# Router logits with tokens on partitions, a split row lookup, and b2 products inside the first expert item

**Profiler page.** The page is one execution under the profiler, slowest core; times in us unless marked ns, Lnnn a source line. Parts: engine busy times, 40 slices in busy tenths (PEclk is TensorE's granted clock), DMA queues, the critical chain, the costliest instruction groups (busy, mean ns, idle before and its releaser), DMA issues.

```text
span 1444.2 us, 20829 instructions
## 1 busy us (share of the span) xinstructions
PE 1391.7 (96%) x6775; PEld 1119.3 (78%) x6775; DVE 1249.5 (87%) x1030; ACT 1007.4 (70%) x851; POOL 411.1 (28%) x523
## 2 busy tenths in 40 slices
PE   5999899789999999999999999999999999999996
PEld 4777679468888888888888888888888888888885
DVE  6746653699999999999999999999999999999994
ACT  5765761467777777777777777777777777777773
POOL 6000010323332433333333333333233333332332
PEclk9999999799999999999999999999999999999999
DMA  9223003699999999999999999999999999999981
GB/s 294 89 76 99 31 1 110 212 404 351 375 357 366 371 372 364 368 370 365 364 383 355 370 373 368 375 362 365 362 374 362 363 368 376 362 373 370 369 300 17
DMA packets 136019, 443.56 MB, mean 307 GB/s; under 512 B 16751, under 2 KB 31516, under 8 KB 135996
## 3 DMA queue, kind: packets, MB, share of 16 engines
q1 hardware_dynamic: 120380, 420.13, 78.1%
q0 software_dynamic: 14320, 18.41, 5.5%
q10 hardware_dynamic: 1296, 4.72, 0.8%
HBM read 439.65 MB, written 21.89 MB: 320 GB/s over the span
## 4 chain that ended last, share of the span: by engine, by line
PE 89%; DVE 4%; ACT 4%; issue 1%; DMA 1%; SPq 1%; POOL 1%; POOLq 0%; DVEq 0%; ACTq 0%
PE acc L364 27%; PE acc L365 27%; PE acc L366 26%; PE acc L1575 2%; PE acc L1582 2%; DVE lo L1007 1%; DMA raw<-in_w_in 1%; PE acc L1618 1%; PE acc L1441 1%; ACT prob L845 1%; ACT hi L717 1%; PE acc L1530 1%; PE acc L1427 0%; DVE small L1137 0%; PE acc L1592 0%
## 5 line engine op out<-in xcount | busy, mean ns | idle before, releaser
L717 ACT ACTIVATE hi<-raw 128x2048 fp32r<-128x2048 f32 x398 | 762.8, 1918 | 281.6 <-PE acc L366 278.6
L1007 DVE TENSOR_TENSOR lo<-raw,hi 128x2048 fp32r<-128x2048 f32 x398 | 907.3, 2287 | 59.7 <-ACT hi L717 59.5
L364 PE MATMUL acc<-hi,xt_hi 128*128 128x512 f32 x1024 | 414.0, 404 | 4.0 <-DVE lo L1007 4.0
L365 PE MATMUL acc<-lo,xt_hi 128*128 128x512 f32 x1024 | 401.2, 392 | 0.0
L366 PE MATMUL acc<-hi,xt_lo 128*128 128x512 f32 x1024 | 400.7, 391 | 0.0
L364 PEld LDWEIGHTS acc<-hi,xt_hi 128*128 128x128 f32 x1024 | 192.4, 188 | 51.3 <-issue 8.0
L366 PEld LDWEIGHTS acc<-hi,xt_lo 128*128 128x128 f32 x1024 | 192.2, 188 | 43.9
L365 PEld LDWEIGHTS acc<-lo,xt_hi 128*128 128x128 f32 x1024 | 192.5, 188 | 36.7
L364 PE MATMUL acc<-hi,at_hi 128*128 128x512 f32 x512 | 204.6, 400 | 0.0
L365 PE MATMUL acc<-lo,at_hi 128*128 128x512 f32 x512 | 202.3, 395 | 0.0
L366 PE MATMUL acc<-hi,at_lo 128*128 128x512 f32 x512 | 200.1, 391 | 0.0
(11 more groups left out here) (266 smaller groups left out, 1468.6 us busy)
## 6 DMA issues: line engine op xcount, KB each, us to landing
raw<-in_w SPq DMA_DIRECT2D x384, 1024.0 KB, 7.4
raw<-in_w_in SPq DMA_DIRECT2D x10, 1024.0 KB, 10.5
raw<-in_w_out SPq DMA_DIRECT2D x4, 1024.0 KB, 5.0
b1row<-b_parts POOLq DMA_DIRECT2D x132, 3.0 KB, 4.9
xres<-in_x SPq DMA_DIRECT2D x4, 512.0 KB, 7.7
h_rows<-h ACTq DMA_DIRECT2D x4, 512.0 KB, 2.8
out<-xres ACTq DMA_DIRECT2D x4, 512.0 KB, 10.6
xg<-h_rows,tok_idx POOLq DMA_INDIRECT x34, 6.7
```

The source lines that it names most:

```text
L364: pe.matmul(out_ap, weights[0], moving[0], start=first, stop=False)
L365: pe.matmul(out_ap, weights[0], moving[1], start=False, stop=False)
L717: sc.activation(hi[s][:], raw[slot][:], ACT.Copy).then_inc(hi_ready, 1)
L1007: dve.tensor_tensor(lo[slot][:], raw[slot][:], hi[s][:].bitcast(F32), ALU.subtract).then_inc(lo_vec, 1)
```

**Old kernel.**

| | before |
|---|---|
| median of 3 runs | 1445.66 us |
| profiled execution | 1445.83 us |
| its span | 1444.2 us |
| PE busy | 1391.7 us (96%) |
| DVE busy | 1249.5 us (87%) |
| ACT busy | 1007.4 us (70%) |
| POOL busy | 411.1 us (28%) |
| chain: PE, DVE, ACT | 89%, 4%, 4% |
| mean DMA rate | 307 GB/s |

**Computes.**

```python
h = rms_norm(x, norm1_g)
x = x + concat(rg_lru_group(h), diff_attention_group(h)) @ w_out
x = x + moe_ffn(rms_norm(x, norm2_g), router_w, router_b, w1, b1, w2, b2)

def moe_ffn(h, ...):                       # 512 tokens, d = 1024, 32 experts
    logits = h @ router_w + router_b
    top_val, top_idx = top_k(logits, 4)
    gates = softmax(top_val)
    # every expert e over its own tokens, in blocks of 128:
    hcat = xb @ w1[e] + b1[e]
    gate, up = min(hcat[:, :1024], 7), clip(hcat[:, 1024:], -7, 7)
    y = (gate * sigmoid(1.702 * gate) * (up + 1)) @ w2[e] + b2[e]
    # y times its gate is added to the token's row
```

**Change tried.**

- Logits: the turned h2_t is now the stationary operand and the router weights move, so the result has tokens on partitions. The bias is a product of ones with a row of router_b, in the same accumulation. ScalarE's bias copy and TensorE's turn are gone. Each tile's logits stand between the two chunks of the second half of the next tile's projection. h2 is written, and turned, in two halves.
- choose is cut in two: the choice of experts (choose) and the gates (choose_gates). Those of the last tile come after the first item's row lookup.
- The first item's lookup is split: columns 0 to 7 (token numbers) first, the gate columns 8 to 11 later, in a product of their own. The gather waits only for the first.
- ScalarE makes the first two high parts ahead of the last tile's exponentials, and four instead of two before it turns to the gathered rows.
- The b2 products: the first stands directly ahead of the first item's products, the others behind its chunks 1, 3 and 6; their sums on VectorE behind chunks 2, 3, 5 and 7.

```diff
-BEGUN = 2
+BEGUN = 4
...
-        lg_t = sb("lg_t", [E, P], stack=h_ctx)
+        rb_row = sb("rb_row", [P, E], stack=h_ctx)
+        sb("behind_rb_row", [P, P - E], stack=h_ctx)
...
-        B2_BANK = (4, 2, 0, 4)
+        B2_BANK = (4, 2, 4, 4)
...
-            sp.dma_start(vec_rows[V_RB:V_RB + 1, 0:E], router_b).then_inc(vecs_loaded, 16)
...
-                    sp.wait_ge(lgt_ps, NT)
+                    sp.wait_ge(lg_ps, NT)
...
+            link(pool.memset(rb_row[:], 0.0))
+            pool.dma_start(rb_row[0:1, :], router_b).then_inc(rw_loaded, 16)
             pool.memset(xg[:], 0.0).then_inc(rows_zero, 1)
             link(pool.memset(b1row[:], 0.0))
             link(pool.memset(b1row[2 * STRIP:2 * STRIP + 1, :], 1.0))
             pool.memset(b1row[3 * STRIP:3 * STRIP + 1, :], 1.0).then_inc(rows_zero, 1)
             pool.wait_ge(rows_zero, 2)
             load_b1(0, 0)
-            pool.wait_ge(h2_ready, NT)
-            pool.wait_ge(lgt_ps, NT)
+            pool.wait_ge(h2_ready, 2 * NT)
+            pool.wait_ge(lg_ps, NT)
...
-            current(0, 0)
+            pool.tensor_tensor(pos_cur[:], pos[:, 0, :], item_off[:, 0:1].broadcast_to([P, NT]), ALU.subtract)\
+                .then_inc(cur_ready, 1)
+            pool.tensor_copy(rcur[:, :, 0:8], route[:, 0, :, 0:8]).then_inc(cur_ready, 1)
             pool.wait_ge(idx_ready, 1)
             pool.tensor_copy(tok_idx[:], learned[:, 1:2]).then_inc(tok_ready, 1)
             gather(0)
-            pool.wait_ge(learned_ps, 1)
+            pool.wait_ge(gates_done, NT)
+            pool.tensor_copy(rcur[:, :, 8:12], route[:, 0, :, 8:12]).then_inc(rcur_gates, 1)
+            pool.wait_ge(gate0_ps, 1)
             current(1, 1)
+            pool.wait_ge(gate0_ready, 1)
...
-            def logits_out(t):
-                sc.wait_ge(lgt_ps, t + 1)
+
+            for t in range(NT):
                 if t >= 1:
-                    sc.wait_ge(lg_ps, t)
-                sc.activation(lg_t[:], acc[0:E, 6, 0:P], ACT.Identity, bias=vec[0:E, V_RB:V_RB + 1])\
-                    .then_inc(lgt_ready, 1)
-
-            for t in range(NT):
+                    gate_exp(t - 1)
                 sc.wait_ge(x1_done, 2 * t + 2)
                 link(sc.activation(h2sq[:], xres[:, t, :], ACT.Square, accum_out=small[:, SS + t:SS + t + 1]))
                 rstd(small[:, RS + t:RS + t + 1], small[:, SS + t:SS + t + 1], 1.0 / D,
                      small[:, TMP:TMP + 1]).then_inc(rstd2, 1)
-                if t >= 1:
-                    logits_out(t - 1)
-                sc.wait_ge(h2_ready, t + 1)
+                sc.wait_ge(h2_ready, 2 * t + 2)
                 sc.dma_start(h2_rows[P * t:P * t + P, :], h2[t % 2][:]).then_inc(h2_stored[t], 16)
                 sc.wait_ge(h2t_ps, 2 * t + 1)
                 if t >= 2:
-                    sc.wait_ge(lgt_ps, t - 1)
+                    sc.wait_ge(lg_ps, t - 1)
                 sc.activation(h2_t[t % 2][:, 0:4, :], acc[:, 4, :].rearrange("p (k n) -> p k n", k=4),
                               ACT.Copy).then_inc(h2t_act, 1)
-                if t >= 1:
-                    gate_exp(t - 1)
-            logits_out(NT - 1)
+            for c in range(BEGUN - 2):
+                hi_part(first_chunk(c))
...
-            for c in range(BEGUN):
+            for c in range(BEGUN - 2, BEGUN):
...
+            by_e, four = "p k e -> p e k", [P, TOP_K, E]
+
             def choose(t):
-                by_e, col = "p k e -> p e k", route[:, :, t, :]
                 dve.wait_ge(lg_ps, t + 1)
                 link(dve.max(top8[:], acc[:, 7, 0:E]))
                 link(dve.max_index(idx8[:], top8[:], acc[:, 7, 0:E]))
                 dve.tensor_scalar(g4[:, 6:7], top8[:, 0:1], -1.0, None, ALU.mult).then_inc(top_ready, 1)
-                four = [P, TOP_K, E]
                 link(dve.tensor_tensor(pick[:], iota_e[:].unsqueeze(1).broadcast_to(four),
                                        idx8[:, 0:TOP_K].unsqueeze(2).broadcast_to(four), ALU.is_equal))
                 dve.tensor_reduce(chosen[:, t, :], pick[:].rearrange(by_e), AX_X, ALU.max).then_inc(tile_routed, 1)
+
+            def choose_gates(t):
+
+                col = route[:, :, t, :]
...
-                link(dve.tensor_tensor(col[:, :, 10], rest[:], col[:, :, 9], ALU.subtract))
+                dve.tensor_tensor(col[:, :, 10], rest[:], col[:, :, 9], ALU.subtract).then_inc(gates_done, 1)
             def h2t_half(t):
                 dve.wait_ge(h2t_ps, 2 * t + 2)
                 if t >= 2:
-                    dve.wait_ge(lgt_ps, t - 1)
+                    dve.wait_ge(lg_ps, t - 1)
...
-                if t >= 2:
-                    choose(t - 2)
+                    choose(t - 1)
                 add_mix(t, 1)
+                if t >= 1:
+                    choose_gates(t - 1)
                 dve.wait_ge(rstd2, t + 1)
                 if t >= 2:
                     dve.wait_ge(h2_stored[t - 2], 16)
-                dve.scalar_tensor_tensor(h2[t % 2][:], xres[:, t, :], small[:, RS + t:RS + t + 1], gain[:],
-                                         ALU.mult, ALU.mult).then_inc(h2_ready, 1)
+                for g in range(2):
+                    half = slice(512 * g, 512 * g + 512)
+                    dve.scalar_tensor_tensor(h2[t % 2][:, half], xres[:, t, half], small[:, RS + t:RS + t + 1],
+                                             gain[:, half], ALU.mult, ALU.mult).then_inc(h2_ready, 1)
             h2t_half(NT - 1)
-            for t in range(NT - 2, NT):
-                choose(t)
+            choose(NT - 1)
...
-            def learn(n, held_before=True):
+            def learn(n):
                 dve.wait_ge(learned_ps, n + 1)
-                if held_before:
-                    dve.wait_ge(held_ready, n)
-                    dve.wait_ge(tok_ready, n)
+                dve.wait_ge(held_ready, n)
+                dve.wait_ge(tok_ready, n)
...
+
+            def learn_rows():
+                dve.wait_ge(learned_ps, 1)
+                dve.tensor_reduce(learned[:, 0:2], acc[:, 7, 0:8].rearrange("p (a b) -> p a b", b=4), AX_X, ALU.add)\
+                    .then_inc(learned_ready, 1)
+                dve.wait_ge(learned_ready, 1)
+                dve.scalar_tensor_tensor(learned[:, 1:2], learned[:, 1:2], spare[:, 0:1], learned[:, 0:1],
+                                         ALU.mult, ALU.subtract).then_inc(below_ready, 1)
+                dve.wait_ge(below_ready, 1)
+                dve.tensor_scalar(learned[:, 1:2], learned[:, 1:2], -1.0, spare[:, 0:1], ALU.mult, ALU.add)\
+                    .then_inc(idx_ready, 1)
+
+            def learn_gate():
+                dve.wait_ge(gate0_ps, 1)
+                dve.tensor_reduce(learned[:, 2:3], acc[:, 7, 8:12].rearrange("p (a b) -> p a b", b=4), AX_X, ALU.add)\
+                    .then_inc(gate0_ready, 1)
...
-            learn(0, held_before=False)
+            learn_rows()
+            choose_gates(NT - 1)
             lo_part(first_chunk(0))
+            learn_gate()
             mark(1)
-            add_b2(0)
-            add_b2(1)
-            learn(1)
-            add_b2(2)
             for g in range(2):
                 xt_lo_half(g, g + 1, FIRST_XG[g])
             lo_part(first_chunk(1))
-            for c in range(BEGUN, W1C):
+            learn(1)
+            for c in range(2, W1C):
                 lo_part(first_chunk(c))
                 if c == 2:
+                    add_b2(0)
+                if c == 3:
+                    add_b2(1)
                     mark(2)
-                if c == 3:
-                    add_b2(3)
                 if c == 4:
                     extra_items()
                 if c == 5:
                     learn(2)
+                    add_b2(2)
                 if c == 6:
                     item_tables()
+                if c == 7:
+                    add_b2(3)
...
-            pe.wait_ge(vecs_loaded, 16 * 9)
+            pe.wait_ge(vecs_loaded, 16 * 8)
...
-            def mix_half(t, g):
+            def mix_half(t, g, between=None):
                 if t == 0:
                     pe.wait_ge(exp_done, 2 * NA)
                 if t >= 2:
                     pe.wait_ge(x1_done, 2 * (t - 2) + g + 1)
                 pe.wait_ge(ya_lo_ready, t + 1)
                 for j in range(2 * g, 2 * g + 2):
+                    if j == 2 * g + 1 and between is not None:
+                        logits(between)
...
-                pe.wait_ge(h2_ready, t + 1)
-                if t >= 1:
-                    pe.wait_ge(h2t_act, t)
-                    pe.wait_ge(h2t_vec, t)
                 for g in range(2):
+                    pe.wait_ge(h2_ready, 2 * t + g + 1)
+                    if t >= 1:
+                        pe.wait_ge((h2t_act, h2t_vec)[g], t)
                     for k in range(4):
                         ins = pe.transpose(acc[:, 4 + g, P * k:P * k + P], h2[t % 2][:, P * (4 * g + k):P * (4 * g + k) + P],
                                            ident[:])
```

(74 more changed lines are left out.)

**Estimate beforehand.** TensorE was taken to run without pause in the expert loop, passing any shift on. First item's products about 7.5 us earlier, about 3.5 us given back, 4 us left: 1445.7 - 4.0 = 1441.7 us, range 1438.4 to 1444.8.

**Outcome.** About level: a run takes 0.5% more time than it did.

The changed kernel takes 1453.15 us (median of 6 runs, 1451.51 to 1453.86) against 1445.55 us before in the same comparison (6 runs, 1445.43 to 1448.38). The ratio is 1.005, 95% interval 1.004 to 1.0059: 7.6 us slower. The profiled execution took 1452.92 us, its span is 1451.2 us, 7.0 us more than before.

The account below looks back on a forecast made before the run.

Parts of the forecast that it names:

- The rival named: Whole kernel: dearer logits, first products at low clock and b2 sums delaying VectorE's splits spend the gain, 1447 us; no own chance.
- Logits, forecast as 1.7 us net: Front end, last tile's logits: about 3.3 us go, about 1.5 us given back, h2 delay and halving 0.6 us each.
- The last tile's gates taken off the way to the ranks (pos), 1.6 us: Front end, routing of the last tile: its gates leave the way to pos, 1.6 us.
- GpSimd's cast of the row numbers falls from 2.19 to about 0.2 us: Front end, ahead of the gather: the index cast, 2.19 us beside a split, should fall to 0.2 us.
- The gather of the first item's rows issued 5.3 us earlier and turned at once: Front end: gather issued 5.3 us before 274.35, its turn's 3.5 us wait gone; first item's products about 7.5 us earlier.
- The first item's added b2 work and lookup give back 3.5 us: Back end, first item: three b2 sums and a lookup on VectorE, three products on TensorE; about 3.5 us given back.
- The loop passes any shift on: Loop over experts: TensorE has no pause, so whatever the first item reaches earlier or later is passed to the end.

**Why the prediction was wrong.**

It said 1441.7 us, 4 us faster; the kernel took 1453.15 us, 7.6 us slower. The main cause is a step the prediction did not have at all.

**The missing step: ScalarE is held by the last b2 sum.** ScalarE's program has, behind the first item's sigmoid, a wait for all four b2 sums and then the four stores of x to the output. The change moved the fourth sum on VectorE from behind chunk 3 to behind chunk 7 of the first item, from 292.3 to 307.5 us. So ScalarE stood from 296.4 to 308.7 us, issued four stores until 311.6, split its part of the second item's rows, read the item count and made the second item's first high part at 313.98 instead of 307.21 us. VectorE and TensorE stood behind it, and after a pause of 4.6 us TensorE ran its next 12 products at the lower of its two levels (granted clock 0.50, 1.2 GHz, against 1.00 in the same stretch before), 0.43 us apart instead of 0.23, which is 2.4 us more. With the stores and their wait moved to GpSimd and nothing else changed the kernel took 1446.58 us, 6.6 us less. With ScalarE still waiting for the sum but GpSimd issuing the stores it took 1448.39 us: the wait alone is 1.8 us, the four issues and what follows them the larger part. With only the fourth b2 product and sum moved in the old kernel every run was slower, by 3.4 to 9.0 us (five runs near 1449.2 us, five near 1454). The prediction asked what the b2 sums cost VectorE, and never who waits for the last of them. All of it could be read in the old kernel: the wait for four sums, and ScalarE's stores at 296.77 us with the fourth sum at 292.33.

The Trainium skill, page Perfetto Trace Analysis, section DMA Optimizations, says that where descriptor generation is the bottleneck, balancing the DMAs over the engines that can issue them may help. The runs agree in the outcome, 4.8 us less with the stores issued by GpSimd and the same wait; what ScalarE's 2.9 us of issues are spent on no trace shows.

**The rival named was 6 us short of the time and half right.** It said that the new logits would cost twice as much and the b2 sums hold up VectorE's splits, so that the gain is spent and the kernel takes 1447 us. The logits do not cost more, and the changed kernel took 1453.15 us. Once ScalarE isn't held, the second half of it is what is left: 1446.58 us, the gain spent inside the first item.

**Logits, forecast as 1.7 us net: wrong, 0.15 us were lost.** Two terms were off. The prediction hid half of the last tile's logits under VectorE's copy and took away the bias copy and the turn behind them, 3.3 us in all. From the end of h2's turn to the first top-8 it is 3.7 us (261.01 to 264.73) instead of 5.3 (259.27 to 264.58), 1.6 us less: the copy lasts 0.7 us and can't hide half of 3.43 us, and the bias product adds 0.27. Given back were 1.75 us instead of 1.5, as that turn ends at 261.01 instead of 259.27. It starts 1.0 us later, and it takes 1.88 us instead of 1.11: the third tile's logits no longer stand ahead of it, so TensorE was idle for 3.62 us, and the granted clock of the turn was 0.55 instead of 1.00. Loading 128 columns for 32 moving ones costs per tile, loads and products together, what loading 32 for 128 did: 1.79 us at the full clock against 1.86, not twice as much. No run changed the logits alone.

**The last tile's gates taken off the way to the ranks (pos), 1.6 us: right.** From top-8 to pos it is 1.94 us (264.73 to 266.67) against 3.57 us (264.58 to 268.15).

**GpSimd's cast of the row numbers falls from 2.19 to about 0.2 us: right,** 0.2 us. VectorE runs small operations of the gates beside it instead of a split. The Trainium skill, page SBUF — State Buffer, section Who interferes with whom, says that a VectorE instruction with two SBUF inputs contends with a GpSimd instruction that reads SBUF. By that rule the split, which reads raw and hi, held the cast, and the two traces agree: 2.19 us beside a split, 0.2 us without. The hold has moved and is not gone: GpSimd's copy of the gate columns now stands beside a split and takes 2.10 us (272.07 to 274.17).

**The gather of the first item's rows issued 5.3 us earlier and turned at once: right in kind, 1.9 us short.** It was issued 3.4 us earlier, and the missing 1.9 us are those of the logits. It landed after 4.5 us (4.4 said) and was turned at once. The first item began at 279.81 instead of 284.97 us, 5.2 us earlier where 7.5 were said.

**The first item's added b2 work and lookup give back 3.5 us: too small.** Three sums of 1.2 us and a lookup of 0.6 already made 4.2 us on a VectorE without pauses. VectorE reached the last step of the first item at 308.60 us against 308.29, so all 5.2 us and 0.3 more were used up. Three sums of 1.14 us and one lookup of 0.6 us are 4.0 us of it; the other 1.5 us are waits. The largest is new: VectorE stands 2.24 us until 283.25 us for the second lookup, which the change put behind TensorE's first chunk. What it costs alone no run shows. With the three terms (products and sums) left out and the stores on GpSimd the kernel took 1443.56 us, 3.0 us less than with them. So even without ScalarE's hold the change would not have brought its 4 us: it took 1446.58 us, which can't be told from the old kernel's 1445.69 us (ratio 1.0004, interval 0.9994 to 1.0014).

**Neither half of the change gains alone.** The routing with the b2 terms at their old places took 1448.13 us, since three b2 products at 275.5 to 282.2 us stood before the earlier gathered rows, and the second lookup came later. The new b2 places with the old routing took 1456.32 us, ScalarE's hold included; without the hold this half was not run.

**The loop passes any shift on: right.** Items are 35.63 us apart in all traces, and the 7.19 us of the second item's output copy are there, unchanged, at the end.

**What to carry to other kernels.**

When work is moved later, list every engine whose program has a wait for its end, and read from the trace when that engine passes the wait today; here a wait that ScalarE used to pass 3 us after its event, at no cost, became a 12 us hold. Alone it cost 1.8 us; with the DMA issues behind it, in front of the next stage's first work, 6.6. Stores that nobody needs soon should not stand in the program of the engine that starts the next stage: put them behind that stage's first work, or on an engine with time. Work under a wait is free only until it moves out: three b2 sums of 1.14 us stood in VectorE's waits during the routing, and in the first item, where VectorE has hardly a pause, the three terms cost 3.0 us. Products taken out of a gap can also have been what broke the gap up: with the third tile's logits gone from ahead of the last tile's turn, TensorE idled for 3.62 us instead of under 1, and the turn ran at about half clock.

**What the runs showed of the hardware.**

- Four issues of 512 KB stores by ScalarE took 1.86 us in the kernel before and 2.91 us after, where the four took 0.34, 0.45, 0.81 and 1.21 us. In the changed kernel the read of the item count that followed took 1.19 us; where ScalarE had issued nothing just before, 0.17 us. Why isn't settled.
- TensorE's granted clock was 1.00 for the last tile's turn of h2 in the kernel before, after pauses of under 1 us, and 0.55 in the changed one, after 3.62 us idle; the turn took 1.11 and 1.88 us. In all five traces with the new routing TensorE is idle for 3.6 us there and the turn takes 1.9 to 2.0 us.
- In five of the eight traces (all experiments but the one with the change and b2 at its old places) the last item is 1.6 us longer than in the other three. With the stores on GpSimd the first output copy there is 0.3 us ahead of the kernel before (1418.40 to 1418.70 us), the last one 1.3 us behind (1434.17 to 1432.87). The granted clock falls after a pause of TensorE's of 2 us that all kernels have there, and that left it at 1.00 in the other three. The window 1420 to 1424 us, before and then with stores on GpSimd:

```profile
1420.00:1424.00 4.00, 2.92 (x15) 2.49 (x16) 3.49 (x3) 2.53 (x3) 1.63 (x1) 1.00 0.23 24
```

```profile
1420.00:1424.00 4.00, 3.21 (x13) 2.60 (x14) 3.58 (x4) 2.53 (x4) 1.62 (x1) 0.77 0.31 36
```

So 1 to 2 us of a time can hang on how a short pause falls; differences of that size between two such kernels say little of their order, and the second item's copy is the better mark. By it the stores on GpSimd take away 7.5 us (358.71 to 351.23), and their kernel stands 0.3 us ahead of the old one.
